# A hybrid decoder block on eight Trainium2 cores: the gates turned by transposes, twelve products and the maximum's turn moved, two weight splits moved

## The chip, the cores and the metric

The kernel runs on all 8 cores of one Trainium2 chip. Every core executes the same program on its own window of the input. The metric is the device time in microseconds of the slowest core.

## The reference, cut to what matters

One layer: a norm, one input projection, three groups of heads that each gate their result, one output projection, a residual and a final norm.

```python
hn = rms_norm(x, norm_g)                       # x: (1, 1024, 1024)
proj = hn @ w_in                               # three groups of columns
# 6 gated-DeltaNet heads: causal convolution of 4 taps, SiLU, l2 norm, then per chunk
g_log = -exp(gdn_a_log) * softplus(g_a + gdn_dt_bias);  beta = sigmoid(g_b)
t_mat = strict_lower((k * beta) @ k.T * decay) + eye   # inverted by a triangular solve
s = s * exp(g_last) + k_c.T @ v_new                    # the state, chunk by chunk
# 6 mLSTM heads: matrix memory with a running maximum m that steadies the exponentials
m_new = maximum(b_last + m, max(log_end))
h = num / maximum(abs(den), exp(-m));  h_ml = rms_norm(h * sigmoid(m_o)) * silu(m_z)
# 4 heads of cross-attention into 256 memory tokens
o_mem = softmax(q_x @ k_mem.T * D ** -0.5) @ v_mem * silu(x_z)
out = rms_norm(x + concat(o_gdn, h_ml, o_mem) @ w_out, final_norm_g)
```

All heads have width 128, the mixing width is 2048, and everything is float32.

## The kernel before, in words

**What a core computes.** Each core puts out 128 rows. Its window has 1024 tokens in 8 chunks of 128 (`NC`), and its own rows are the last chunk (`OWN`). For the recurrent heads it needs keys, values and gates of the whole window, for the rest only the own chunk.

**Products in three terms.** Activations and weights are split into a high part, rounded to fp32r, and a low part, the rest. One product of float32 is three TensorE products, high by high, high by low and low by high (`TERMS` = 3), for each of the 8 steps of the contraction (`KT`). The high part of a weight slot (256 columns, 1 MB) is made by ScalarE in one copy of 128x2048 (`split_hi`, L787 to L794). The low part is made by VectorE in four quarters of 128x512, each a subtraction (`lo_quarters`, L1129 to L1140); `split_lo(s)` makes all up to slot `s`, `spare` makes some at a fixed place of the program. SyncE issues the slots' transfers into a ring of four places as these come free; four late slots of the output projection have places of their own (`xn_raw`).

**Order of the work.** Each engine runs one program written in order; engines meet at semaphores. The head of the program, on TensorE from L1867: 12 warming transposes; for each step k the gate products (`gates`, L1839, 48 rows: 24 gates from the weights' high part, 24 from its low part, which have to be added) and the first half of the first keys (`first_keys(0, k)`); the sums of squares of x (L1875, 8 products with two columns, for 1/rms); the gates turned from rows to tokens (L1881, 8 products with 24 columns by a 48x24 matrix `pick` of zeros and ones, which adds the two halves at the same time; GpSimd makes `pick` at L677 to L681); two products that spread 1/rms over the partitions as a row (L1887, called the 1/rms product below; ScalarE copies its result to `r_row`, L770); and the second half of the first keys. VectorE forms the operand of that product, `r_diag`, and then multiplies the turned gates by 1/rms (L1213).

Then `keys(0)` (L1914) turns the keys of head 0, once ScalarE has put out their SiLU (L878); before that come three taps of the convolution on VectorE (L1248). Independent products are laid between the dependent steps: `project(upto)` issues products of the input projection or of the memory's keys and values until its count of ticks is reached, so the numbers in its calls set how many products stand between two steps. A line of TensorE in the profile thus names the shape of the product, L1764 or L1770, and not its place.

The running maximum is a scan on VectorE over rows (`m_rows`, L1311). TensorE turns it back to tokens in 16 transposes of 6 rows (L1963); it is followed by `m_diag` (L1967), `values(0)` and the second of two `table_sums`. VectorE splits slot 5 between the scan and its reading of the turned maximum, and slot 9 (L1534) behind the first block inverses; the transfer of slot 9 is issued behind the last product of slot 5 and these inverses.

Then come six heads, h = 0 to 5. VectorE's part of the start of a head is `blocks(h, ...)` (L1524): it finishes the head before (L1454), may split weights (`spare`, L1547), inverts the 16x16 blocks (`inverted`, L1476 to L1500; its input `b_pairs` comes by a transfer), and takes the next keys and their taps (L1234, L1248).

The last head is followed by a chain of 8 steps, one for each chunk, each with an `rhs` on VectorE. The last mLSTM head runs beside it: TensorE turns it (`m_turn`, L2000), ScalarE copies it and takes an exponential and a sigmoid (`m_first`, L974 to L982), and TensorE goes on (`m_pairs`, L2004). The turned head outputs, the mixed heads, get their high part from ScalarE (`turned_hi`, L1003 to L1007) and feed the output projection, whose weights are the slots from `FIRST_OUT`; `LATE` is `FIRST_OUT` + 4, so `LATE + 3` is the last slot.

## Time and profile before

| | |
|---|---|
| median of 3 runs | 549.23 us (547.53 to 585.25) |
| profiled execution | 549.04 us |
| its span, slowest core (core 6) | 547.3 us |
| spans of the 8 cores | 540.0 to 547.3 us |
| TensorE busy | 516.9 us, 94% |
| VectorE busy | 393.0 us, 72% |
| ScalarE busy | 318.0 us, 58% |
| GpSimd busy | 35.0 us, 6% |
| moved by DMA | 55.46 MB |

The span runs from the first to the last recorded instruction of a core; the time of the execution is a little longer. Busy times overlap. Each row of a timeline has the start, the busy time, the engine and line, the instruction, and in brackets the idle time ahead of it with what ended that; a row may stand for several instructions (x8). The columns of a window are its length, then busy us (and instructions) of TensorE's products, its weight loads, VectorE, ScalarE and GpSimd, then TensorE's granted clock, the busy share of the DMA engines and GB/s.

### The profile page before, as it was taken

The page shows a single profiled execution, that of the slowest core. Times are in us where ns is not written, and L with a number is a line of the kernel's source. Part 1 is how long each engine was busy: PE and PEld are TensorE (multiplying, and loading weights), DVE is VectorE, ACT ScalarE, POOL GpSimd, SP SyncE. Part 2 cuts the span into 40 slices and gives each one's busy share as a digit, 9 for nine tenths or more (in the row PEclk, how much of TensorE's full clock was granted, in tenths as well). Part 3 has the DMA queues.
Part 4 walks back from the last instruction along what each step waited for, and adds up shares of the span by engine and source line. Part 5 has one row for each costly group of instructions (what it writes and reads, how often), then busy time and mean ns, then how long its engine had stood idle before and what let it go on. Part 6 is the DMA issues. An engine that isn't in the chain of part 4 may idle for free.

```text
span 547.3 us, 11690 instructions; the slowest of 8 cores (540.0 to 547.3 us)
## 1 busy us (share of the span) xinstructions
PE 516.9 (94%) x4780; PEld 471.5 (86%) x4780; DVE 393.0 (72%) x967; ACT 318.0 (58%) x667; POOL 35.0 (6%) x58
## 2 busy tenths in 40 slices
PE   4999999999999998999999999999998999998895
PEld 2677989889998888998889988899987899997884
DVE  3989896487376895776565869657769757787784
ACT  4978974356395528734186662469442857574722
POOL 3011100000010001100010100001000101000001
PEclk9999989999999999999999999999999999999999
DMA  8962235606004342002220231400423300454701
GB/s 195 349 236 78 78 90 180 213 2 232 1 1 157 90 129 110 1 2 87 86 80 1 77 117 59 156 1 2 154 88 95 148 1 1 138 190 156 230 1 40
DMA packets 25574, 55.46 MB, mean 101 GB/s; under 512 B 13616, under 2 KB 18480, under 8 KB 20528
## 3 DMA queue, kind: packets, MB, share of 16 engines
q1 hardware_dynamic: 25376, 54.44, 30.6%
q8 instruction: 38, 0.62, 0.5%
q10 hardware_dynamic: 144, 0.26, 0.1%
q14 instruction: 16, 0.13, 0.1%
HBM read 53.39 MB, written 1.31 MB: 100 GB/s over the span
## 4 chain that ended last, share of the span: by engine, by line
PE 55%; DVE 17%; ACT 13%; DMA 8%; issue 5%; POOLq 0%; SPq 0%; POOL 0%; DVEq 0%
PE ps L1770 28%; PE ps L1764 10%; DVE w_lo L1140 3%; ACT w_hi L794 2%; ACT gu_hi L784 2%; DVE kc L1248 2%; DMA xn_raw<-in_w_out 2%; PE ps L2208 2%; DMA b_pairs<-cut 2%; PE ps L1785 2%; DMA w_raw<-in_w_in 2%; DMA w_raw<-in_w_mem_kv 1%; PE ps L2221 1%; PE ps L1839 1%; PE ps L1926 1%
## 5 line engine op out<-in xcount | busy, mean ns | idle before, releaser
L1770 PE MATMUL ps<-w_hi,xn 128*128 128x256 f32 x1024 | 211.8, 293 | 3.3 <-DVE w_lo L1140 1.8
L1770 PEld LDWEIGHTS ps<-w_hi,xn 128*128 128x128 f32 x1024 | 164.9, 190 | 5.5 <-DVE w_lo L1140 2.2
L1770 PE MATMUL ps<-w_lo,xn 128*128 128x256 f32 x512 | 148.3, 290 | 0.0
L1764 PE MATMUL ps<-xn,w_hi 128*128 128x512 f32 x384 | 122.0, 398 | 1.0 <-DVE w_lo L1140 1.0
L1140 DVE TENSOR_TENSOR w_lo<-w_raw,w_hi 128x512 fp32r<-128x512 f32 x156 | 101.6, 681 | 7.1 <-ACT w_hi L794 5.1
L1770 PEld LDWEIGHTS ps<-w_lo,xn 128*128 128x128 f32 x512 | 97.4, 190 | 0.4
L1764 PEld LDWEIGHTS ps<-xn,w_hi 128*128 128x128 f32 x384 | 71.5, 190 | 17.1 <-DVE w_lo L1140 1.9
L1764 PE MATMUL ps<-xn,w_lo 128*128 128x512 f32 x192 | 75.6, 394 | 0.0
L794 ACT ACTIVATE w_hi<-w_raw 128x2048 fp32r<-128x2048 f32 x38 | 72.1, 1915 | 4.3 <-DMA w_raw<-in_w_mem_kv 3.7
L1764 PEld LDWEIGHTS ps<-xn,w_lo 128*128 128x128 f32 x192 | 36.3, 189 | 7.5
L1700 DVE TENSOR_SCALAR zed<-ps,sm 128x128 f32<-128x128 f32 x48 | 16.8, 349 | 31.1 <-PE ps L2208 30.7
L830 ACT ACTIVATE kend<-ps,wend 128x128 f32<-128x128 f32 x42 | 15.2, 362 | 30.5 <-PE ps L1770 30.5
L824 ACT ACTIVATE own<-ps,rstd_tiles 128x256 f32<-128x256 f32 x16 | 7.6, 474 | 31.7 <-PE ps L1770 31.7
L1234 DVE TENSOR_TENSOR raw<-ps,r_row 128x512 f32<-128x512 f32 x24 | 16.3, 684 | 13.1 <-PE ps L1764 10.5
L1248 DVE SCALAR_TENSOR_TENSOR kc<-raw,first,kc 128x1024 f32<-128x1024 f32 x18 | 23.1, 1284 | 1.9 <-ACT kc L873 1.4
L1693 DVE SCALAR_TENSOR_TENSOR rhs<-ps,tab,vc 128x128 f32<-128x128 f32 x42 | 14.6, 347 | 13.2 <-PE ps L2202 13.1
L1248 DVE SCALAR_TENSOR_TENSOR vc<-raw,first,vc 128x1024 f32<-128x1024 f32 x18 | 23.0, 1277 | 1.2 <-ACT vc L873 1.1
L1711 DVE SCALAR_TENSOR_TENSOR state<-state,tab,ps 128x128 f32<-128x128 f32 x36 | 12.5, 346 | 12.9 <-PE ps L2221 12.4
L992 ACT ACTIVATE mnd<-ps,tab 128x129 f32<-128x129 f32 x6 | 2.2, 370 | 31.2 <-PE ps L2009 31.2
L2208 PE MATMUL ps<-rhs,minv_t 128*128 128x128 f32 x84 | 17.2, 285 | 1.9 <-DVE rhs L1693 1.6
L708 POOL TENSOR_TENSOR sm<-sm,minus_half 128x1 f32<-128x1 f32 x6 | 7.1, 1191 | 184.0 <-DVE sm L1421 184.0
L873 ACT ACTIVATE kc<-raw,first 128x1024 f32<-128x1024 f32 x6 | 6.9, 1152 | 19.8 <-DVE raw L1234 19.8
(356 smaller groups left out, 1019.1 us busy)
## 6 DMA issues: line engine op xcount, KB each, us to landing
w_raw<-in_w_in SPq DMA_DIRECT2D x30, 1024.0 KB, 6.0
w_raw<-in_w_mem_kv SPq DMA_DIRECT2D x4, 1024.0 KB, 10.7
w_raw<-in_w_out SPq DMA_DIRECT2D x4, 1024.0 KB, 6.6
xn_raw<-in_w_out SPq DMA_DIRECT2D x4, 1024.0 KB, 9.3
x_in<-in_xt SPq DMA_DIRECT2D x7, 512.0 KB, 11.7
w_raw<-in_w_in SPq DMA_DIRECT2D x2, 512.0 KB, 10.5
mem_raw<-in_mem_t SPq DMA_DIRECT2D x1, 1024.0 KB, 10.9
mem_tok<-in_mem SPq DMA_DIRECT2D x2, 512.0 KB, 18.0
```

The costliest lines, as they stand in the source:

```text
L784: ins = act.activation((gu_his[h % 2] if h else gu_hi_0)[:, c, :], upper[:, :], ACT.Copy, scale=g_hi[:, c:c + 1].bitcast(F32))
L794: act.activation(high_of(s)[:, :, cols], src, ACT.Copy).then_inc(w_hi_done, 1)
L830: act.activation(kend[:, part % 2, :], ps[:, bank, 0:P], ACT.Copy, scale=wend[:, n, part:part + 1])
L1140: ins = dve.tensor_tensor(low, raw_part, high_of(s)[at].bitcast(F32), ALU.subtract)
L1234: dve.tensor_tensor(raw[:, b, LEAD + half * HALF:LEAD + (half + 1) * HALF], ps[:, i % 2 if n else FIRST_BANKS[i], :], r_row[:, cols], ALU. ...
L1248: ins = dve.scalar_tensor_tensor(out=dst, in0=raw[:, b, FIRST + tap:FIRST + tap + SEQ], scalar=params[:, col:col + 1], in1=dst, op0=ALU.mu ...
L1693: dve.scalar_tensor_tensor(out=rhs[:, c % 2, :], in0=ps[:, 2, 0:P], scalar=tab[:, h, T_NE, c:c + 1], in1=vc[:, c, :], op0=ALU.mult, op1=AL ...
L1700: dve.tensor_scalar(zed[:, c % 2, :], ps[:, 3, 0:P], sm[:, late_row(h) if c < OWN else weight_row(h), c:c + 1], None, ALU.mult)\
L1711: ins = dve.scalar_tensor_tensor(out=state[:, :], in0=state[:, :], scalar=tab[:, h, T_L, c:c + 1], in1=ps[:, 6, 0:P], op0=ALU.mult, op1=AL ...
L1764: return pe.matmul(dst, (wh, wh, wl)[term][:, k, :], (xh, xl, xh)[term][:, k, :], start=(j == 0), stop=(j == UNIT - 1))
L1770: return pe.matmul(dst, (xh, xh, xl)[term][:, k, :], (wh, wl, wh)[term][:, k, :], start=(j == 0), stop=(j == UNIT - 1))
L2208: pe.matmul(ps[:, 3, 0:P], minv_t[:, c, :], vc[:, 0, :] if c == 0 else rhs[:, c % 2, :], start=True, stop=True).then_inc(S["g_y"], 1)
```

## The change: transposes for the gates, and five things moved

What it does, part by part:

1. `pick` is gone, with the three GpSimd instructions that made it. TensorE no longer waits for the second signal of the constants.
2. The gates are turned by 8 transposes of 48 rows, whose results lie side by side (48 columns a chunk, 384 in all). VectorE copies one half, adds the other, then multiplies by 1/rms: three instructions of 192 columns for one.
3. `first_keys(1, 0)` and `first_keys(1, 1)`, 12 products of 512 columns, stand between the sums of squares and the gate transposes. Before, 6 of them stood between the gates and the 1/rms product, 6 behind it.
4. 12 products of 256 columns move from behind `values(0)` to ahead of the turn of the maximum, so that the turn and `values(0)` both come 12 products later; the 8 between them stay, and the later counts are as they were.
5. `spare` in `blocks`: most quarters, 4 in odd heads and 0 in even ones, now 4 in all but h = 2. For h = 1 to 3 nothing changes; for h = 4, four quarters come ahead of the block inverses.
6. On ScalarE `m_first` of the last mLSTM head comes ahead of the last slot's `split_hi`.

```diff
@@ GpSimd
-            pool.tensor_copy(later_r[:, :], later[:, :])
-            chain.done(pool.affine_select(out=pick[:, :], in_=ones[0:2 * GATES, 0:GATES], compare_op=ALU.not_equal, fill=0.0,
-                                          base=0, pattern=[[-1, GATES]], channel_multiplier=1))
-            chain.done(pool.affine_select(out=pick[:, :], in_=pick[:, :], compare_op=ALU.not_equal, fill=0.0,
-                                          base=-GATES, pattern=[[-1, GATES]], channel_multiplier=1))
-            pool.tensor_tensor(pick[:, :], ones[0:2 * GATES, 0:GATES], pick[:, :], ALU.subtract).then_inc(S["consts"], 1)
+            pool.tensor_copy(later_r[:, :], later[:, :]).then_inc(S["consts"], 1)
@@ ScalarE, last head
                     split_hi(LATE + 2)
+                    m_first(h, ALL_UNITS)
                     split_hi(LATE + 3)
-                    m_first(h, ALL_UNITS)
@@ VectorE, head of the program
-            chain.done(dve.tensor_tensor(gt[:, :, :, :].rearrange("p c g r -> p c (g r)"),
-                                         ps[:, 1, 0:NC * GATES].rearrange("p (c n) -> p c n", c=NC),
-                                         over(rstd_tiles[:, 0:NC], GATES), ALU.mult))
+            both = ps[:, 1, 0:2 * NC * GATES].rearrange("p (c two n) -> p c two n", c=NC, two=2)
+            turned_gates = gt[:, :, :, :].rearrange("p c g r -> p c (g r)")
+            chain.done(dve.tensor_copy(turned_gates, both[:, :, 0, :]))
+            chain.done(dve.tensor_tensor(turned_gates, turned_gates, both[:, :, 1, :], ALU.add))
+            chain.done(dve.tensor_tensor(turned_gates, turned_gates, over(rstd_tiles[:, 0:NC], GATES), ALU.mult))
@@ VectorE, blocks
                 if h < GH - 1:
-                    spare(cum, "vt", "d1", 4 * (h % 2))
+                    spare(cum, "vt", "d1", 0 if h == 2 else 4)
@@ TensorE, head of the program
             mm.then_inc(S["x_ss"], 1)
+            first_keys(1, 0)
+            first_keys(1, 1)
             pe.wait_ge(S["unit_out"], 2)
-            pe.wait_ge(S["consts"], 2)
             for c in range(NC):
-                mm = pe.matmul(ps[:, 1, c * GATES:(c + 1) * GATES], gz[:, c * P:(c + 1) * P], pick[:, :], start=(c == 0),
-                               stop=(c == NC - 1), skip_group_check=True)
+                mm = pe.transpose(ps[:, 1, 2 * c * GATES:2 * (c + 1) * GATES], gz[:, c * P:(c + 1) * P],
+                                  ident[0:2 * GATES, 0:2 * GATES])
             mm.then_inc(S["gate_turned"], 1)
-            first_keys(1, 0)
             for half in range(2):
                 pe.wait_ge(S["x_diag"], half + 1)
...
-            for k in range(1, KT):
+            for k in range(2, KT):
                 first_keys(1, k)
@@ TensorE, maximum
             rows_of(i_t)
-            project(done + 108)
+            project(done + 120)
             pe.wait_ge(S["gate_m"], 1)
...
-            project(done + 116)
+            project(done + 128)
             values(0)
```

How TensorE's order changes in the head of the program, before (`x8` stands for eight instructions in a row; L1764 is a product of the first keys):

```order
L1875 MATMUL ps<-ones,acc 128x2 x8
L1881 MATMUL ps<-pick,gz 128x24 x8
L1764 MATMUL ps<-xn,w_hi 128x512 x2
L1764 MATMUL ps<-xn,w_lo 128x512
L1764 MATMUL ps<-xn,w_hi 128x512 x2
L1764 MATMUL ps<-xn,w_lo 128x512
L1887 MATMUL ps<-r_diag,ones 128x512 x2
L1764 MATMUL ps<-xn,w_hi 128x512 x2
```

and after, where these lines are L1760, L1871, L1878 and L1883:

```order
L1871 MATMUL ps<-ones,acc 128x2 x8
L1760 MATMUL ps<-xn,w_hi 128x512 x2
L1760 MATMUL ps<-xn,w_lo 128x512
L1760 MATMUL ps<-xn,w_hi 128x512 x2
L1760 MATMUL ps<-xn,w_lo 128x512
L1760 MATMUL ps<-xn,w_hi 128x512 x2
L1760 MATMUL ps<-xn,w_lo 128x512
L1760 MATMUL ps<-xn,w_hi 128x512 x2
L1760 MATMUL ps<-xn,w_lo 128x512
L1878 MATMUL ps<-ident,gz 128x48 x8
L1883 MATMUL ps<-r_diag,ones 128x512 x2
```

The gates are turned behind 12 large products, and nothing stands any more between them and the 1/rms product. On VectorE the end of head 3 and the start of the blocks of h = 4, before (`w_lo` are the quarters, `b_inv` and `block_step` the inverses, `kc_113` the next head's keys under their taps):

```order
L1454 SCALAR_TENSOR_TENSOR own<-og,sm,own 128x128
L1476 COPY b_inv<-block_ident 64x256
L1234 TENSOR_TENSOR raw<-ps,r_row 128x512
L1486 TENSOR_TENSOR block_step<-b_pairs,b_inv 64x14
...
L1248 SCALAR_TENSOR_TENSOR kc_113<-raw,first,kc_113 128x1024 x3
L1234 TENSOR_TENSOR raw<-ps,r_row 128x512
L1140 TENSOR_TENSOR w_lo<-w_raw,w_hi 128x512 x4
L1519 TENSOR_TENSOR odd<-by_rows,half_of 128x256
```

and after:

```order
L1450 SCALAR_TENSOR_TENSOR own<-og,sm,own 128x128
L1134 TENSOR_TENSOR w_lo<-w_raw,w_hi 128x512 x4
L1472 COPY b_inv<-block_ident 64x256
L1230 TENSOR_TENSOR raw<-ps,r_row 128x512
L1482 TENSOR_TENSOR block_step<-b_pairs,b_inv 64x14
...
L1244 SCALAR_TENSOR_TENSOR kc_112<-raw,first,kc_112 128x1024 x3
L1230 TENSOR_TENSOR raw<-ps,r_row 128x512
L1515 TENSOR_TENSOR odd<-by_rows,half_of 128x256
```

The four quarters have moved from behind the three taps to ahead of the inverses. ScalarE beside the last chain, before (`xn<-xn_raw` is the last slot's split, `mkq` to `own` are `m_first`, `mx_hi` the mixed heads):

```order
L794 ACTIVATE w_hi<-w_raw 128x2048
L794 ACTIVATE xn<-xn_raw 128x8x256
L977 ACTIVATE mkq<-ps 128x256
L978 ACT_TABLE_LOAD
L978 ACTIVATE mdm<-ps 128x128
L982 ACT_TABLE_LOAD
L982 ACTIVATE own<-own 128x128
L1007 ACTIVATE mx_hi<-ps,first 128x128 x2
```

and after:

```order
L788 ACTIVATE w_hi<-w_raw 128x2048
L971 ACTIVATE mkq<-ps 128x256
L972 ACT_TABLE_LOAD
L972 ACTIVATE mdm<-ps 128x128
L976 ACT_TABLE_LOAD
L976 ACTIVATE own<-own 128x128
L788 ACTIVATE xn<-xn_raw 128x8x256
L1001 ACTIVATE mx_hi<-ps,first 128x128 x2
```

The split has moved from ahead of the copy to behind the sigmoid.

## Rows read from the trace of the kernel before

**Rows 1.** The cores: span and mean granted clock

```profile
core 2: 546.0 us, clock 0.989
...
core 6: 547.3 us, clock 0.996
core 7: 542.9 us, clock 0.991
```

**Rows 2.** Windows, core 6: busy us of each engine, PEclk, DMA share, GB/s

```profile
50.00:69.00 19.00, 18.75 (x155) 17.95 (x153) 17.47 (x36) 17.79 (x43) 3.99 (x4) 1.00 0.30 109
69.00:76.00 7.00, 5.98 (x43) 5.59 (x42) 6.93 (x15) 4.84 (x10) 0.96 (x1) 0.76 0.55 169
85.00:120.00 35.00, 35.00 (x269) 30.96 (x268) 21.94 (x53) 17.61 (x24) 0.00 (x0) 1.00 0.40 125
...
360.00:440.00 80.00, 75.87 (x723) 69.27 (x723) 55.95 (x144) 46.35 (x104) 4.26 (x4) 1.00 0.25 84
```

**Rows 3.** Timeline, core 6, ScalarE then VectorE: start, us, instruction, [idle before <-releaser]

```profile
38.76 1.91 ACT L794 ACTIVATE w_hi<-w_raw 128x2048 fp32r<-128x2048 f32 x1 [3.72 <-DMA w_raw<-in_w_mem_kv]
...
48.34 1.06 ACT L878 ACTIVATE kc<-kc 128x1024 f32<-128x1024 f32 x1 [1.19 <-DVE kc L1248]
...
37.68 0.35 DVE L1213 TENSOR_TENSOR gt<-ps,rstd_tiles 128x192 f32<-128x192 f32 x1
...
41.26 0.69 DVE L1234 TENSOR_TENSOR raw<-ps,r_row 128x512 f32<-128x512 f32 x1 [2.24 <-ACT r_row L770]
```

**Rows 4.** Timeline, core 6, TensorE, 30 to 80

```profile
33.95 1.96 PE L1881 MATMUL ps<-pick,gz 48*128 48x24 f32 x16
...
37.31 1.88 PE L1887 MATMUL ps<-r_diag,ones 128*128 128x512 f32 x4
...
49.45 1.09 PE L1914 MATMUL ps<-ident,kc 128*128 128x128 f32 x8 [0.69 <-ACT kc L878]
...
68.69 0.28 PE L1770 MATMUL ps<-w_hi,mem_hi 128*128 128x256 f32 x1
...
68.92 0.28 PE L1770 MATMUL ps<-w_hi,mem_lo 128*128 128x256 f32 x1
70.22 1.15 PE L1963 MATMUL ps<-ident,m_rows 6*128 6x6 f32 x16 [1.02 <-DVE m_rows L1311]
```

**Rows 5.** Timeline, core 6, ScalarE then TensorE, 80 to 100

```profile
92.06 1.92 ACT L794 ACTIVATE w_hi<-w_raw 128x2048 fp32r<-128x2048 f32 x1 [0.59 <-DMA w_raw<-in_w_in]
...
96.84 0.63 PE L1764 MATMUL ps<-xn,w_hi 128*128 128x512 f32 x2
```

**Rows 6.** Core 4: timeline of ScalarE, and a window

```profile
41.30 0.60 ACT L770 ACTIVATE r_row<-ps 128x512 f32<-128x512 f32 x1 [1.42 <-PE ps L1887]
...
35.00:41.00 6.00, 6.00 (x17) 4.53 (x18) 3.69 (x8) 2.03 (x3) 1.52 (x1) 0.50 0.18 76
```

**Rows 7.** Timeline, core 6, head 4: VectorE, then TensorE

```profile
402.60 0.17 DVE L1486 TENSOR_TENSOR block_step<-b_pairs,b_inv 64x14 f32<-64x14 f32 x1 [2.59 <-DMA b_pairs<-cut]
...
415.47 2.49 DVE L1140 TENSOR_TENSOR w_lo<-w_raw,w_hi 128x512 fp32r<-128x512 f32 x4
...
418.01 0.39 PE L1770 MATMUL ps<-w_hi,xn 128*128 128x256 f32 x1 [1.81 <-DVE w_lo L1140]
```

**Rows 8.** Timeline, core 2, TensorE: head 4, and the last chain

```profile
415.70 0.39 PE L1770 MATMUL ps<-w_hi,xn 128*128 128x256 f32 x1 [0.77 <-DVE w_lo L1140]
...
518.79 0.49 PE L2004 MATMUL ps<-mkq 128*128 128x128 f32 x2 [2.78 <-ACT mdm L978]
```

**Rows 9.** Timeline, core 6, ScalarE then TensorE, 508 to 545

```profile
516.22 1.92 ACT L794 ACTIVATE xn<-xn_raw 128x2048 fp32r<-128x2048 f32 x1 [2.87 <-DMA xn_raw<-in_w_out]
...
521.53 0.61 ACT L1007 ACTIVATE mx_hi<-ps,first 128x128 fp32r<-128x128 f32 x2
...
515.04 0.27 PE L2000 MATMUL ps<-ident,own 128*128 128x128 f32 x1
...
520.05 0.49 PE L2004 MATMUL ps<-mkq 128*128 128x128 f32 x2 [1.71 <-ACT mdm L978]
```

More of the change, by code:

```diff
@@ L322, in build @@
         minus_half = sb("minus_half", [P, 16])
-        pick = sb("pick", [2 * GATES, GATES])
         gcol = sb("gcol", [P, 4])
```

## The prediction

> **What bounds the kernel now.** I looked first at the list of cores [rows 1]: the time is that of the slowest, core 6 with a span of 547.3 us. Core 2 stands at 546.0, core 7 at 542.9. So a gain counts only if core 2 gets it as well as core 6. Then the windows of core 6 [rows 2]: TensorE is busy 18.75 of 19 us from 50 to 69 and 35.00 of 35 from 85 to 120. It is the bound, and what can go are its waits and the time that it spends at 1.2 GHz. From 69 to 76 its granted clock is 0.76 on average: 7 us times 0.24 is 1.7 us of full clock lost.
>
> Third, the timelines of the places that the change touches. At the start [rows 3] ScalarE waits 3.72 us for the weights of slot 4, splits them (38.76 to 40.7) and only then copies the row of 1/rms, for which VectorE waits 2.24 us. From there the chain runs through the first keys' taps to their SiLU (48.34 + 1.06 = 49.40). TensorE is ready earlier and waits 0.69 us to turn the keys at 49.45 [rows 4]. So on core 6 a weight transfer, ScalarE and VectorE set the start, not TensorE. At the running maximum TensorE waits 1.02 us for the scan [rows 4], and the low clock follows right behind. In the fourth head (h = 4) it waits 1.81 us for a low part of weights [rows 7], on core 2 0.77 [rows 8]. At the end it waits 1.71 us for an exponential [rows 9], on core 2 2.78 [rows 8]; the exponential stands behind the split of the last slot, which waits 2.87 us for its transfer [rows 9].
>
> **Gate transposes, and 12 products ahead of them.** Before, 8 products in 16 passes took 1.96 us [rows 4]. Now 8 transposes stand there. The trace has none of this shape; the nearest are 16 transposes of 6 rows in 1.15 us and 8 of 128 rows in 1.09 us [rows 4], so 0.6 to 1.1 us. I take 0.8 and a gain of 1.2 us for TensorE. The twelve large products are only moved. TensorE is then ready for the keys at 49.45 - 0.69 - 1.2 = 47.6 and still gets them at 49.45: on core 6 the term is 0. A gain is excluded, since the chain ahead of the SiLU is not shorter; a loss is the price of the longer wait (rivals).
>
> The row of 1/rms must not come late. Six large products stood between 35.91 and 37.31, 0.24 us each. Now TensorE reaches the 1/rms product at 33.95 + 12 x 0.24 + 0.8 = 37.6 instead of 37.31, and its operand is ready at 37.7, where VectorE goes on to the gates [rows 3]. ScalarE takes the result after 40.6, two us later. Hidden.
>
> VectorE gets a copy and an addition of 192 columns, at 0.35 us as the row of the same size [rows 3]: 0.7 us, so the gates are set at about 39.2 instead of 38.4. Behind them stand a quarter of a split and the first keys, and these wait 2.24 us for ScalarE. That wait covers them; without it they would cost 0.7. Term 0, bounds 0 and 0.7. GpSimd loses three instructions that nobody waits for.
>
> On core 4 the tiny products came with a granted clock of 0.50 from 35 to 41, and ScalarE waited 1.42 us for the 1/rms product [rows 6]. With 2.9 us of large products between the small ones this wait should go: up to 1.4 us for such cores, 0 for core 6.
>
> **Maximum turned 12 products later.** One of these products takes 0.12 us (two of them between the starts at 68.69 and 68.92), twelve 1.43 us [rows 4]. They start at 69.04, so the maximum is turned at 70.5 instead of 70.22; VectorE splits four quarters (2.49 us, as rows 7) before it reads it, so these 0.3 us are hidden. TensorE gains the hole from 69.04 to 70.22, 1.2 us. If the clock stays at 2.4 GHz, it also gains the 1.7 of above. Bounds of the clock part 0 and 1.7; I take 1.6, since the clock is at 1.00 for 19 us before [rows 2]. Core 6: -2.8. For core 2 I take the hole alone: -1.2.
>
> What is late next: slot 9. ScalarE waits 0.59 us for its weights and splits them until 93.98, VectorE's four quarters end 2.49 later at 96.5, and TensorE begins with them at 96.84 [rows 5, 7]: 0.3 us of slack. The transfer is issued behind a product and the block inverses, so it comes earlier by less than TensorE does. I take 0.45 us back, bounds 0 and 2.8.
>
> **Split moved in the fourth head.** Four quarters (2.49 us) go from behind the key taps to ahead of the block inverses, where VectorE waits 2.59 us for a transfer anyway [rows 7]. So the inverses start as before, and what follows the taps comes 2.4 us earlier; TensorE's wait goes: -1.81 on core 6, -0.77 on core 2. If the transfer were there at once, the inverses would start up to 2.4 us later, but the same 2.4 us are gone before TensorE's next need. Bounds 0 and -1.81.
>
> **Last slot's split behind the exponential.** ScalarE's work for the last mLSTM head (from 518.14, where the split ends, to 521.6, where the mixed heads begin) is 3.5 us, the split 1.92, the mixed heads' high part 0.6 [rows 9]. It now begins when the head is turned, 515.04 + 0.31 = 515.35, and ends at 518.9; the split (data there since 516.2) ends at 520.8, the mixed heads at 521.4 instead of 522.14: -0.74. The wait for the exponential goes, but most of it comes back two us later, at the fifth step of the chain, where VectorE's rhs stands behind the mixed heads' low part. On core 2 the wait is 1.07 us longer, all of it later landing, so -1.8. In general the old order ends 5.9 us after the landing, the new one 6.05 us after the turn: a core whose transfer lands first loses the difference.
>
> **Sum.** Core 6: 547.3 - 2.8 + 0.45 - 1.81 - 0.74 = 542.4. Core 2: 546.0 - 1.2 + 0.45 - 0.77 - 1.8 = 542.7, the slowest. The profiled execution took 549.04 us, 1.7 more than its span, so 544.4 us. It lies 0.2 us from the median of the runs, 549.23.
>
> **A rule against it.** Core 6 fell to 1.2 GHz behind a wait of 1.02 us with 16 transposes after it; 1.81 us of waiting with products after it, in the fourth head, left the clock at 1.00 [rows 2]. The Trainium skill (TensorE: Matmul & The Clock Gate, Part 4: PE-mode transpose) says that a transpose does not count as work for the clock in the way a product does; the trace agrees as far as these two places go. By that rule the longer wait ahead of the eight key transposes is the next place where the clock falls, and the times are those of rivals 2 and 4.
>
> **Rivals.**
> (1) The forecast, 544.4: chance 0.45.
> (2) The clock falls once on a slow core, in the wait ahead of the keys, which grows from 0.69 to 1.9 us, or at the last chain's fifth step. Price as at the maximum [rows 2], 1.7 us: 546.1. For it: 1.02 us was enough once. Against: 1.81 us was not. Chance 0.27.
> (3) Slot 9's weights land as late as today, or later, and the start gives its 2.8 us back there: core 6 544.8, and with a landing 2 us later 546.8, time 548. For it the slack of 0.3 us; against, that its issue moves too. I give the middle, 547.2, chance 0.1.
> (4) Slower. The clock falls ahead of the keys and stays at 0.50 as long as on core 4 [rows 6], 6 us, 3.0 lost; TensorE then sets decays and maximum, the 1.6 of the maximum are not regained, and the moved wait of the last chain costs another 1.7. Core 6: 542.4 + 3.0 + 1.6 + 1.7 = 548.7, time 550.4. It is slower than before from 4.9 us of lost clock. Chance 0.08.
> (5) Slot 9 gives nothing back and the waits of the last chain shrink on all slow cores by another 2 us, as landings come earlier: 542.0, chance 0.1.
>
> **Numbers.** 2% is 11 us, about what a measurement of this kernel can tell from no change; no case reaches it on either side, so 0.96 within it and 0.02 for each side. The range is 541.5 to 548.2: it leaves out the slower case and little else.
>
> **What would show it.** Right: TensorE waits 1.2 to 2.8 us for the keys' SiLU; no wait at the maximum and a granted clock of 1.00 from 69 to 76; the table sums behind it 1 to 3 us earlier; no wait for a low part in the fourth head; no wait for the last exponential, but 1.5 to 2 us at the fifth step's rhs. Wrong: a granted clock under 1 between 49 and 56; over 1 us of waiting ahead of slot 9; the SiLU of the first keys later than now; the fourth head's inverses so late that TensorE waits for them.

## The result, and the profile after

The changed kernel takes 546.75 us (median of 10 runs, 545.86 to 576.01), the kernel before 549.42 us in the same series. The ratio is 0.9963 (0.9946 to 0.9979), so 2.0 us faster; forecast were 4.8 us and 544.4 us. In some executions, two of these ten, half of the chip runs at a lower clock for a while; the ratio leaves such executions out and the medians do not, which is why the medians are 2.7 us apart. A second series gave 0.9952 (0.9936 to 0.9968), 2.6 us. The profiled execution took 545.88 us, with a span of 543.2 us.

The cores of the changed kernel:

```profile
core 0: 543.2 us, clock 0.995
...
core 3: 543.0 us, clock 0.993
...
core 6: 541.2 us, clock 0.996
core 7: 541.1 us, clock 0.993
```

The slowest core before, core 6 with 547.3 [rows 1], is now in the middle, and cores 0 and 3 are last. The mean of the eight spans fell from 543.5 to 541.1 us, and two cores went up, core 3 from 540.5 and core 5 from 540.2 to 541.9. That is the first thing to see: which core is last changed, and the forecast followed core 6.

Windows of core 3 after, columns as in [rows 2]:

```profile
69.00:76.00 7.00, 7.00 (x66) 6.80 (x65) 6.89 (x16) 6.06 (x14) 0.96 (x1) 1.00 0.51 164
514.00:517.00 3.00, 1.10 (x10) 0.90 (x8) 1.01 (x5) 2.18 (x3) 0.00 (x0) 1.00 0.03 5
517.00:523.00 6.00, 5.87 (x37) 5.87 (x38) 4.02 (x10) 0.37 (x1) 0.00 (x0) 0.72 0.00 0
```

Behind the maximum TensorE is busy for the whole 7 us at a clock of 1.00, where core 6 had 5.98 us and 0.76 [rows 2]. At the end of the program the clock now falls instead, to 0.72 in the mean of six microseconds, behind a stretch in which TensorE was busy for 1.10 of 3 us.

TensorE's timeline after, core 3 (the gate transposes, the first key transposes, the scores of the cross-attention, the fifth step of the last chain):

```profile
36.50 0.70 PE L1878 MATMUL ps<-ident,gz 48*128 48x48 f32 x8
...
49.06 1.09 PE L1910 MATMUL ps<-ident,kc 128*128 128x128 f32 x8 [1.76 <-ACT kc L872]
...
92.50 1.99 PE L1980 MATMUL ps<-memk,xqt 128*128 128x256 f32 x8 [0.79 <-ACT xqt L956]
...
517.13 0.49 PE L2204 MATMUL ps<-rhs,minv_t 128*128 128x128 f32 x2 [2.03 <-DVE rhs L1689]
```

The transposes take 0.70 us; 0.8 was taken. The wait ahead of the keys is 1.76 us here (0.12 to 2.77 over the cores). TensorE has a new wait, 0.79 us for the turned queries, and the wait at the fifth step is 2.03 to 2.05 us on every core. On core 7 the wait ahead of the keys was 2.77 us, and the clock fell behind it:

```profile
45.00:48.00 3.00, 0.67 (x3) 0.21 (x2) 2.90 (x5) 1.80 (x2) 0.00 (x0) 1.00 0.43 104
48.00:52.00 4.00, 3.55 (x18) 3.56 (x19) 3.90 (x9) 3.90 (x12) 1.91 (x1) 0.59 0.44 184
```

Behind the waits stand ScalarE, VectorE and SyncE. After, core 3, ScalarE (slot 9's split; the last slot's split), VectorE (the mixed heads' low part), then SyncE's issues ahead of h = 4:

```profile
90.05 1.92 ACT L788 ACTIVATE w_hi<-w_raw 128x2048 fp32r<-128x2048 f32 x1 [1.66 <-DMA w_raw<-in_w_in]
...
513.77 1.90 ACT L788 ACTIVATE xn<-xn_raw 128x2048 fp32r<-128x2048 f32 x1
...
516.21 0.61 DVE L1434 SCALAR_TENSOR_TENSOR mx_lo<-ps,first,mx_hi 128x128 fp32r<-128x128 f32 x2 [1.99 <-ACT mx_hi L1001]
...
394.11 0.38 SPq L619 DMA_DIRECT2D cut<-by_rows  x1
397.81 0.46 SPq L623 DMA_DIRECT2D b_pairs<-cut  x1
```

Slot 9 is waited for 1.66 us (before 0.59 on core 6, [rows 5], and not at all on core 3), and the queries' copy stands behind its split. The last two rows are the block pairs of h = 4, which go out to memory (`cut`) and come back (`b_pairs`); the second transfer is issued when the first has landed, here 3.70 us later. Nothing in the change touches these transfers, and yet before it was 2.19 us on core 3:

```profile
393.36 0.38 SPq L620 DMA_DIRECT2D cut<-by_rows  x1
395.55 0.46 SPq L624 DMA_DIRECT2D b_pairs<-cut  x1
```

Core 6 was not typical of the kernel before, either. Core 2, at the same two places as in [rows 4]:

```profile
50.03 1.04 PE L1914 MATMUL ps<-ident,kc 128*128 128x128 f32 x8
...
69.81 1.15 PE L1963 MATMUL ps<-ident,m_rows 6*128 6x6 f32 x16 [0.69 <-DVE m_rows L1311]
```

Core 6 alone waited for the first keys (0.69 us); on the seven others TensorE came last there. At the maximum the eight cores waited 0.18 to 1.04 us, and only cores 0, 5 and 6 as much as 1 us.

To read all cores at once, the execution was cut into eight stages at TensorE instructions that every kernel has, and the stages averaged over the eight cores. Times are us: K up to the first key transposes, G on to the first table sums, M on to the second, X on to the scores of the cross-attention, H on to the values of h = 4, F on to the values of h = 5, L on to the turn of the last mLSTM head, E on to the core's end. Behind them stand the mean and the longest span, and on how many of the eight cores the granted clock fell between 31 and 42 us / behind the wait for the first keys / at the maximum / in stage E; the last column is the ratio to the kernel before.

```
            K     G     M      X     H      F     L     E     mean  max   low clock ratio
before     49.65 5.36  21.31 16.50 299.52 74.97 44.20 32.05  543.5 547.3  6/0/2/2
changed    48.16 5.86  20.25 16.78 299.71 73.90 44.22 32.22  541.1 543.2  2/1/0/3  0.9963
u_head     49.95 5.52  20.26 16.88 299.59 73.38 44.22 32.00  541.8 543.9  4/0/0/2  0.9937
u_max      49.29 6.11  21.78 16.49 299.92 74.01 44.17 32.27  544.0 546.6  0/3/4/3  0.9990
u_h4       49.13 6.11  20.24 16.70 299.98 76.85 44.18 32.22  545.4 547.4  0/3/0/3  1.0009
u_tail     49.45 5.95  20.25 17.02 300.03 74.38 44.18 32.42  543.7 551.5  3/2/0/3  0.9984
p_warm     48.44 5.84  20.26 16.59 299.67 73.41 44.20 32.55  541.0 542.4  2/1/0/4  0.9928
b_warm4    49.51 5.64  21.57 16.50 299.48 77.22 44.21 31.67  545.8 549.5  3/1/3/2  1.0028
t_mix      48.55 5.72  20.27 16.99 299.60 74.12 44.18 29.78  539.2 540.8  1/0/0/0  0.9905
t_row      48.97 5.86  20.26 16.95 299.60 73.99 44.17 32.57  542.4 545.7  0/1/0/4  0.9959
best       48.27 5.85  20.26 16.70 299.65 73.44 44.20 29.84  538.2 540.0  1/1/0/0  0.9895
pick_mix   49.47 5.45  20.25 16.57 299.43 73.40 44.19 29.71  538.5 540.8  7/0/0/0  0.9920
keys_back  48.42 5.55  20.27 16.69 299.84 73.42 44.18 29.84  538.2 540.0  3/0/0/0  0.9889
xqt_first  48.41 5.98  20.25 16.49 301.41 73.47 44.19 29.84  540.0 543.0  1/2/0/0  0.9919
chg_again  48.70 5.96  20.24 16.90 299.65 74.19 44.20 32.01  541.9 545.2  1/2/0/2  0.9952
warm_again 48.87 5.95  20.25 16.72 299.43 73.42 44.18 32.33  541.1 543.8  0/2/0/3  0.9924
only_max   50.14 5.40  20.24 16.69 299.86 74.80 44.22 31.98  543.3 546.7  6/0/0/1  0.9968
only_tail  49.53 5.42  21.73 16.51 299.83 74.90 44.21 32.12  544.2 547.1  5/0/3/3  1.0010
```

Some stages repeat to 0.03 to 0.15 us (M with part 4, F with part 5 and the longer stream, E in `t_mix` and `best`), so such a table tells more than the ratios, whose intervals are 0.15 to 0.25% to each side (0.8 to 1.3 us). K and E scatter by the landings and the clock.

### The profile page after: what moved, and what is told of

Same layout as the page of the kernel before. It is cut to its first block, busy times and chain, and to the rows that moved or that the text cites. A ratio compares the mean times of both kernels' runs of the same rounds, so it can differ in the third digit from the quotient of the medians.

```text
span 543.2 us, 11672 instructions; the slowest of 8 cores (538.8 to 543.2 us)
## 1 busy us (share of the span) xinstructions
PE 515.1 (95%) x4772; PEld 469.8 (86%) x4772; DVE 393.7 (72%) x969; ACT 317.8 (59%) x667; POOL 34.4 (6%) x55
## 4 chain that ended last, share of the span: by engine, by line
PE 52%; DVE 20%; ACT 15%; DMA 6%; issue 6%; POOL 0%; POOLq 0%; SPq 0%; DVEq 0%
PE ps L1766 24%; PE ps L1760 10%; DVE w_lo L1134 4%; DMA w_raw<-in_w_in 3%; ACT w_hi L788 3%; ACT gu_hi L778 2%; DVE kc L1244 2%; PE ps L2204 2%; PE ps L2078 2%; PE ps L1781 2%; PE ps L2217 2%; ACT gu_lo L770 1%; PE ps L2198 1%; DMA w_raw<-in_w_mem_kv 1%; PE ps L1922 1%
## 5 line engine op out<-in xcount | busy, mean ns | idle before, releaser
L1760 PE MATMUL ps<-xn,w_hi 128*128 128x512 f32 x384 | 122.1, 398 | 1.2 <-DVE w_lo L1134 1.2
L1760 PEld LDWEIGHTS ps<-xn,w_hi 128*128 128x128 f32 x384 | 71.4, 189 | 17.1 <-DVE w_lo L1134 2.1
L1760 PE MATMUL ps<-xn,w_lo 128*128 128x512 f32 x192 | 75.6, 394 | 0.0
L1760 PEld LDWEIGHTS ps<-xn,w_lo 128*128 128x128 f32 x192 | 36.4, 189 | 7.6
L1696 DVE TENSOR_SCALAR zed<-ps,sm 128x128 f32<-128x128 f32 x48 | 16.8, 350 | 31.9 <-PE ps L2204 31.4
L818 ACT ACTIVATE own<-ps,rstd_tiles 128x256 f32<-128x256 f32 x16 | 7.6, 473 | 31.7 <-PE ps L1766 31.7
L1781 PE MATMUL ps<-vx,kend 128*128 128x129 f32 x84 | 16.5, 278 | 2.5 <-ACT vx L825 2.3
```

Source lines behind the costliest of these rows:

```text
L1696: dve.tensor_scalar(zed[:, c % 2, :], ps[:, 3, 0:P], sm[:, late_row(h) if c < OWN else weight_row(h), c:c + 1], None, ALU.mult)\
L1760: return pe.matmul(dst, (wh, wh, wl)[term][:, k, :], (xh, xl, xh)[term][:, k, :], start=(j == 0), stop=(j == UNIT - 1))
L1781: pe.matmul(ps[:, 7, 0:P + 1], kend[:, part % 2, :], vx[:, part % 2, :], start=(part == 0), stop=(part == OWN - 1)).then_inc(S["m_fed"], 1)
```

## The experiments

**One part left out at a time.** Four kernels, each the changed one with a part undone (`u_head` is the kernel before with parts 4 to 6).

```diff
@@ u_tail
-                    m_first(h, ALL_UNITS)
                     split_hi(LATE + 3)
+                    m_first(h, ALL_UNITS)
@@ u_max
-            project(done + 120)
+            project(done + 108)
...
-            project(done + 128)
+            project(done + 116)
@@ u_h4
-                    spare(cum, "vt", "d1", 0 if h == 2 else 4)
+                    spare(cum, "vt", "d1", 4 * (h % 2))
```

> The changed kernel with part 6 undone: the last slot's split stands ahead of the last mLSTM head's copy and exponential again. Read: the stretch from the turn of the last mLSTM head to the end of the core. It was 30.1 to 33.7 us on the cores of the kernel before and 31.4 to 33.0 us on those of the changed kernel. Theory A (the part only trades a wait that hangs on the landing of the last slot for a fixed one of 2.03 us at the fifth step, behind which the clock falls on some cores all the same): the stretch is 30.1 to 33.7 us again, its mean within 0.5 us of the changed kernel's 32.1, and the time within 0.7 us of the changed kernel's, ratio to before 0.995 to 0.998. Theory B (the forecast: -0.7 to -1.8 us on slow cores): the slowest cores are 1 to 2 us later than in the changed kernel, ratio 0.998 to 1.000.

> The changed kernel with part 4 undone: the maximum is turned 12 products earlier, as before. Theory A (the hole costs 1.2 us on every core, since from the first keys' SiLU on each core had the same 27.16 us to the second table sums and has 26.0 now; the clock falls behind it on two of eight cores): 27.1 to 27.2 us from the start of the first key transposes to the second table sums on cores that wait there, 28.7 where the clock falls, and a time 1.2 to 2.8 us above the changed kernel's, less what slot 9 gives back (0.4 to 1.0 us); ratio 0.999 to 1.002. Rival: the start of this stage is set by what comes ahead of the SiLU, and slot 9 takes all of the gain back: time within 0.5 us of the changed kernel's, ratio 0.996.

> The changed kernel with part 5 undone: no quarters ahead of the block inverses of h = 4, the four stand behind the taps. Theory A: TensorE waits 0.4 to 1.8 us for the low part again in h = 4 (on seven of eight cores of the kernel before it was 0.4 to 1.0), and most of it shows in the span, since nothing waits behind it: time 0.4 to 1.0 us above the changed kernel's, ratio 0.997 to 0.998. Rival (the wait comes back at another place of the same head): the stretch from values of h = 4 to values of h = 5 is as long in both, 73.8 us, and the time the same within 0.3 us.

> The changed kernel with parts 1 to 3 undone: gates turned by products with the pick matrix, no 12 products ahead of them. Theory A (the first keys' SiLU is set by the landing of slot 4's weights, ScalarE and VectorE, and parts 1 to 3 only take the low clock between 32 and 41 us away on the cores that have it): the low clock there is back on some cores, the first key transposes start 0 to 1.4 us later on these and not on the others, mean start 48.2 to 49.7, time 0 to 1 us above the changed kernel's, ratio 0.996 to 0.998. Rival (the gain of 1.2 us of the gate transposes goes through to the end): all cores start the key transposes 1 to 1.5 us later, ratio 0.998 to 0.999. Second rival (the longer wait ahead of the keys drops the clock more than it saves): faster without parts 1 to 3 by 0.5 us or more, ratio 0.995 or less.

`u_tail`, 0.9984 (0.9967 to 1.0001): stage E has a mean of 32.42 us against 32.22. Theory A's mean holds; its time does not: the profiled execution had a core with a stage of 36 us, and the ratio is 0.002 to 0.003 above the changed kernel's and at the edge between the two theories. The part needed a run of its own (`only_tail`).

`u_max`, 0.9990 (0.9970 to 1.0009): M is 1.53 us longer, the clock falls on four cores, and X is 16.49 us on all cores, so it is part 4 that brings the wait for the queries behind slot 9. Theory A. TensorE on core 3, and its window:

```profile
69.81 1.16 PE L1959 MATMUL ps<-ident,m_rows 6*128 6x6 f32 x16 [1.02 <-DVE m_rows L1307]
...
69.00:76.00 7.00, 6.19 (x44) 6.00 (x45) 6.86 (x17) 4.80 (x10) 0.96 (x1) 0.76 0.54 164
```

`u_h4`, 1.0009 (0.9985 to 1.0033): neither theory. F is 2.95 us longer than in the changed kernel and 1.88 longer than in the kernel before, whose code it has there. On core 1, VectorE waits for the block pairs, and TensorE behind it:

```profile
399.24 0.17 DVE L1482 TENSOR_TENSOR block_step<-b_pairs,b_inv 64x14 f32<-64x14 f32 x1 [3.51 <-DMA b_pairs<-cut]
...
414.63 0.39 PE L1766 MATMUL ps<-w_hi,xn 128*128 128x256 f32 x1 [2.41 <-DVE w_lo L1134]
```

`u_head`, 0.9937 (0.9914 to 0.9960): without parts 1 to 3 the time is not longer, the second rival by its number. But its reason is not the clock ahead of the keys alone: G is 0.34 us shorter and K 1.8 us longer, which speaks for parts 1 to 3. What speaks against them is F, 73.38 against 73.90 us, a stage 350 us later. The time from the issue of `cut` to that of `b_pairs` ahead of h = 4 was 2.16 to 2.59 us on the 16 cores of the kernel before and `u_head`, and 3.46 to 5.02 us on the 32 cores of the changed kernel and the other three.

**The packet of instructions.** The profile shows that instructions come in packets by queues of their own; one of them, q8, brought 37 packets of 16 KB in the changed kernel. The DMA view of the changed kernel, core 1, from 392.4 to 394.8 in 40 slices; the transfer to `cut` was issued at 391.57:

```profile
GB/s 7 41 93 96 86 358 79 82 81 83 80 82 80 48 26 1 0 0 0 0 0 0 0 0 0 1 4 5 5 6 6 10 3 0 0 0 0 0 0 0
...
q1 hardware_dynamic: 1040, 0.07, 27.1%
q8 instruction: 1, 0.02, 3.3%
```

and of the kernel before, core 1, from 392.0 to 394.2 (issued at 392.04):

```profile
GB/s 0 0 0 0 0 0 0 0 0 0 0 0 0 0 0 0 9 45 101 113 121 118 113 112 108 108 106 76 36 25 1 0 0 0 0 0 0 0 0 0
...
q1 hardware_dynamic: 1040, 0.07, 27.3%
```

The transfer is 1040 small packets. After, one packet of instructions falls among them (the 358), and a few of the small ones come 0.6 to 1.1 us behind the rest (the 1 4 5 5 6 6 10 3). Before, that packet started 0.9 us ahead of the issue, so it is not in the view. TensorE runs 4780 products before and 4772 after: eight gate products had two passes each, a transpose has one, and each pass has its weight load, so part 2 makes the stream 16 instructions shorter and each later packet comes a little later in the program. Two kernels with no other edit tell whether that is it:

```diff
@@ p_warm, on the changed kernel
-WARM = 12
+WARM = 20
@@ b_warm4, on the kernel before
-WARM = 12
+WARM = 4
```

> The changed kernel with 20 warming transposes in place of 12. They lie in the first idle time of TensorE (4.2 us) and do nothing but put 16 instructions (8 transposes, 8 weight loads) back into TensorE's stream, as many as part 2 took out. Theory F (a 16 KB packet of instructions for TensorE falls into the 64 KB transfer of block pairs ahead of h = 4 in the changed kernel and not in the one before, because part 2 shortened the stream): from the issue of that transfer to the issue of the next one 2.2 to 2.6 us on all cores again, not 3.5 to 3.9; values of h = 4 to values of h = 5 in 73.4 us, not 73.9; time 0 to 0.8 us below the changed kernel's. Rival (the transfer is slower because of what parts 1 to 3 do to the data's places or to the landing of weights): 3.5 to 3.9 us as in the changed kernel. Head and tail are as in the changed kernel in both.

> The kernel before with 4 warming transposes in place of 12: 16 instructions fewer ahead of everything, nothing else. Theory F: the transfer of block pairs ahead of h = 4 takes 3.5 to 4.1 us on all cores, TensorE waits 1.9 to 2.4 us for the low part there (0.4 to 1.8 in the kernel before), values of h = 4 to values of h = 5 take 76 to 77.5 us (75.0 before), and the time is 1 to 2.5 us above the kernel before: ratio 1.002 to 1.004. Rival: 2.2 us and 75.0 us as before, ratio 1.000.

Theory F holds both ways, and for all runs: on the 64 cores of the eight kernels with the shorter stream the packet starts 1.0 to 2.4 us behind the issue of `cut`, on the 80 cores of the other ten 0.3 to 1.0 us ahead of it. Since the two edits touch TensorE's stream alone, the packet that they move is one of TensorE's. With the 16 instructions put back, the changed kernel has F in 73.39 to 73.43 us on all cores and a ratio of 0.9928 (0.9912 to 0.9945); SyncE on its core 3:

```profile
391.70 0.38 SPq L619 DMA_DIRECT2D cut<-by_rows  x1
393.90 0.46 SPq L623 DMA_DIRECT2D b_pairs<-cut  x1
```

With 16 taken out, the kernel before has 3.37 to 4.01 us there, F goes from 74.97 to 77.22, and the ratio is 1.0028 (1.0014 to 1.0042). Core 1:

```profile
395.81 0.38 SPq L620 DMA_DIRECT2D cut<-by_rows  x1
399.82 0.46 SPq L624 DMA_DIRECT2D b_pairs<-cut  x1
...
403.06 0.17 DVE L1486 TENSOR_TENSOR block_step<-b_pairs,b_inv 64x14 f32<-64x14 f32 x1 [4.21 <-DMA b_pairs<-cut]
...
418.43 0.39 PE L1770 MATMUL ps<-w_hi,xn 128*128 128x256 f32 x1 [2.41 <-DVE w_lo L1140]
```

That stage now reads as a table of two by two. Packet elsewhere: 74.80 to 74.97 us without part 5, 73.38 to 73.47 with it. Packet in the transfer: 76.85 and 77.22 without part 5, 73.90 to 74.38 with it.

**The tail, and ScalarE's order at the start.**

```diff
@@ t_mix
                     m_first(h, ALL_UNITS)
-                    split_hi(LATE + 3)
                     turned_hi(3)
+                    split_hi(LATE + 3)
@@ t_row
-            split_hi(4)
             row_kept(0)
+            split_hi(4)
             act.wait_ge(S["gate_set"], 1)
```

> The changed kernel with ScalarE's order m_first, high part of the mixed heads, last slot's split. Theory C (the new wait of 2.03 us at the fifth step is the mixed heads' low part on VectorE behind ScalarE's split, and it hides a fall of the clock in 11 of 32 cores): the wait goes, no granted clock under 1.00 from 514 to 526, from the turn of the last mLSTM head to the end 29.5 to 30.2 us on all cores (31.4 to 33.1 in the changed kernel); time 1.5 to 2.5 us below the changed kernel's. Rival (the last slot's low part, now later, is what TensorE waits for next): the same 31.4 us with a wait at one of the next two steps.

> The changed kernel with ScalarE copying the first half of the 1/rms row ahead of the split of slot 4. Theory D (from the 1/rms product to the SiLU the chain is ScalarE's, and it stands behind the landing of slot 4's weights): from the 1/rms product to the first key transposes 9.7 to 10.3 us on all cores (10.3 to 13.0 in the changed kernel), TensorE's wait ahead of the keys at most 0.6 us, no fall of the clock there, keys at 46.5 to 48; of this 0.5 to 1.5 us is given back at slot 9, whose transfer does not come earlier by as much. Time 0.3 to 1.5 us below the changed kernel's. Rival: slot 4's low part comes late and TensorE or the first decays wait for it, time not below the changed kernel's.

`t_mix`, 0.9905 (0.9888 to 0.9921): E is 29.6 to 30.1 us on all cores and the clock stays up; theory C. Its core 3, ScalarE and TensorE:

```profile
511.47 0.61 ACT L1001 ACTIVATE mx_hi<-ps,first 128x128 fp32r<-128x128 f32 x2
511.97 1.91 ACT L788 ACTIVATE xn<-xn_raw 128x2048 fp32r<-128x2048 f32 x1
...
513.03 0.49 PE L2204 MATMUL ps<-rhs,minv_t 128*128 128x128 f32 x2 [0.24 <-DVE rhs L1689]
```

`t_row`, 0.9959 (0.9943 to 0.9975): no gain, theory D is wrong. From the 1/rms product to the keys it takes 11.85 to 11.86 us on seven cores, where the changed kernel had 10.3 to 13.0. ScalarE on core 3:

```profile
38.83 0.60 ACT L764 ACTIVATE r_row<-ps 128x512 f32<-128x512 f32 x1 [3.55 <-PE ps L1883]
39.32 1.91 ACT L788 ACTIVATE w_hi<-w_raw 128x2048 fp32r<-128x2048 f32 x1
...
41.75 0.58 ACT L764 ACTIVATE r_row<-ps 128x512 f32<-128x512 f32 x1
```

The split now lies between the two halves of the row, and the taps need both. Theory D had looked at the first half only; the scatter of the landing is gone, the mean is not better.

**Put together.** `best` is the changed kernel with the edits of `p_warm` and `t_mix`. `pick_mix` is `u_head` with the edit of `t_mix`, `keys_back` is `best` with the 12 products back where they were, and `xqt_first` is

```diff
@@ xqt_first, on best
                 for slot in SPLITS.get(i, ()):
+                    if slot == 9:
+                        act.wait_ge(S["x_qt"], 1)
+                        act.activation(flat(xqt), ps[:, 2, :], ACT.Copy).then_inc(S["x_qc"], 1)
                     split_hi(slot)
```

> The changed kernel with 20 warming transposes (so that the instruction packet misses the transfer ahead of h = 4) and with the mixed heads' high part ahead of the last slot's split. The two gains lie in different stages, so they should add: transfer ahead of h = 4 in 2.2 to 2.8 us, values of h = 4 to values of h = 5 in 73.4 us, from the turn of the last mLSTM head to the end 29.7 us without a fall of the clock. Time 2.4 us below the kernel with 20 warming transposes alone, or 0.5 to 1 us below the one with the mixed heads first alone: 542.5 to 543.5 us, ratio 0.987 to 0.990. Rival: the slowest core is set by falls of the clock ahead of the keys and by slot 9 (0 to 1.4 us), which are still there, and the ratio stays at 0.990.

> The kernel before with parts 4 to 6 of the change and the mixed heads first: parts 1 to 3 left out, with 12 warming transposes, so that TensorE's stream is as long as in the kernel best. Theory H (parts 1 to 3 alone are worth what the first key transposes come earlier, 1.2 us in the mean, less the clock that falls ahead of them on some cores and less what slot 9 takes back): first key transposes at 49.5 to 50 us in the mean (48.4 in best), and the time 0.3 to 1.2 us above best. Rival (they are worth nothing on the slowest core): within 0.3 us of best.

> The kernel best with part 3 undone: gate transposes kept, but right behind the sums of squares, with 6 products between them and the 1/rms product and 6 behind it. Theory G (what part 3 does is to keep the clock up between the small products): a granted clock of 0.50 to 0.9 between 32 and 41 us on 3 to 6 cores again, on none or one in best, TensorE's wait ahead of the keys shorter by what it lost there, and the first key transposes 0.3 to 1.0 us later in the mean. Rival (the landing of slot 4's weights sets the keys on nearly all cores, whatever TensorE does): the mean start of the key transposes within 0.3 us of best. The time is within 0.7 us of best in both.

> The kernel best with ScalarE copying the turned queries of the cross-attention ahead of slot 9's split, not behind it. Theory S (slot 9 gives the gain back in two ways: TensorE waits for these queries behind the split, 0.4 to 0.8 us, and for the slot itself): second table sums to the scores of the cross-attention in 16.49 us on all cores (16.5 to 17.7 in the other kernels with part 4), no wait for the queries; slot 9's low part is 0 to 0.6 us later on cores whose transfer was there first. Time 0 to 0.6 us below best. Rival: what is gained at the scores is lost at slot 9 or at the probabilities just behind, and the first values of h = 1 start as late as in best.

`best` takes 542.14 us against 547.99, 0.9895 (0.9873 to 0.9917), the fastest with `keys_back`. Both stages add as expected (F 73.44, E 29.84). `pick_mix`, 0.9920 (0.9897 to 0.9943) and 543.31 us: without parts 1 to 3, 1.2 us slower at equal F and E; that fits theory H, though the two intervals overlap. `keys_back`, 0.9889 (0.9866 to 0.9913): the low clock between 31 and 42 us is back on three cores, but the keys start 0.15 us later in the mean and G is 0.3 shorter; the rival: part 3 is worth nothing. `xqt_first`, 0.9919 (0.9895 to 0.9943): X is 16.49 us on all cores and no query is waited for, but the next stage grows from 299.65 to 301.41. TensorE, core 3, where it now waits:

```profile
94.59 0.73 PE L1761 MATMUL ps<-xn,w_hi 128*128 128x512 f32 x2 [1.11 <-DVE w_lo L1135]
```

It is slot 9's own low part; the rival holds.

**Four runs on one chip, for what was open.** `chg_again` and `warm_again` are the changed kernel and `p_warm`; `only_max` and `only_tail` are the kernel before with part 4 and with part 6.

> The changed kernel itself, on the same chip and in the same rounds as the next three. If the packet of instructions costs what its stage shows, it is 0.5 to 0.8 us above warm_again; if it costs what the ratios of two calls said, 1.9 us. Ratio to before 0.995 to 0.998.

> The changed kernel with 20 warming transposes. By the stage 0.5 to 0.8 us below chg_again, ratio 0.995 to 0.997; by the earlier ratios 1.9 us below, ratio 0.992 to 0.994. Transfer ahead of h = 4 in 2.2 to 2.8 us again, 73.4 us for that head.

> The kernel before with part 4 alone. The forecast gave 1.2 us for the hole and 1.6 us for the clock where it falls, less 0.45 for slot 9. Theory M (the sum was taken on the one core where the clock falls; two or three of eight have it, and slot 9 takes 0.3 us back): from the first table sums to the scores of the cross-attention 36.8 to 37.2 us in the mean (37.8 in the kernel before), granted clock 1.00 from 69 to 76 on all cores, time 0.7 to 2 us below before, ratio 0.996 to 0.999. Forecast: 2.4 us, ratio 0.9955 or less.

> The kernel before with part 6 alone. Theory A: from the turn of the last mLSTM head to the end 32.0 us in the mean of the cores as before (32.05), 31.4 without and 33.0 with a fall of the clock behind the wait of 2.03 us; time within 0.7 us of before, ratio 0.999 to 1.001. Forecast: 0.7 to 1.8 us off the slowest cores, ratio 0.997 to 0.9985.

`chg_again` took 547.02 us, 0.9952 (0.9936 to 0.9968), `warm_again` 544.99 us, 0.9924 (0.9905 to 0.9943): the packet costs 2.0 us by the medians and 1.5 by the ratios, though F differs by 0.77 us. `only_max`, 0.9968 (0.9952 to 0.9984): 1.8 us, theory M. `only_tail`, 1.0010 (0.9996 to 1.0025): nothing, theory A.

A profile is one execution. The spans of the eight cores are known for every one; averaged over the executions that the ratios count they are, in us:

```
            executions   mean of the cores   slowest core
before          22            543.9             547.3
chg_again        8            542.0             544.3
warm_again       6            541.1             543.1
only_max         9            542.7             545.9
only_tail       10            544.2             547.7
```

The means are good to 0.1 to 0.25 us, the slowest cores to 0.2 to 0.3. By `chg_again` against `warm_again` the packet costs 0.9 us in the mean of the cores, about what stage F shows (0.8), and 1.2 on the slowest. The changed kernel against `p_warm` gave 0.6, with 0.5 in stage F, and 1.1. The packet does not hit the cores alike: F took 73.7 to 75.3 us on the 16 cores of the changed kernel and 73.4 to 73.5 on the 16 of `p_warm` and `warm_again`.

## Why the prediction was off, by its steps

**The sign and the range held, the size did not.** 546.75 us lies within 541.5 to 548.2, but the change measured 2.0 us where 4.8 were forecast. The step that failed is the sum. It added up what the last two cores of one execution had to gain: its term for the tail measured nothing by itself, its term for the maximum was read off core 6 for core 2 as well, and it had no term for the shorter stream. In the mean of the cores the parts add up: 0.5 us off by parts 1 to 3 (spans of `best` against `pick_mix`), 1.2 off by part 4 (`only_max`), 1.5 off by part 5 (stage F), 0.2 on by part 6 (`only_tail`) and 0.9 on by the packet, together 2.1 where 2.0 was measured (543.9 to 542.0). That the range held owes something to luck, as two effects that the sum lacked, the head's gain and the packet's cost, went against each other.

**Not in the sum: the stream's length.** The step "gate transposes" asked what the new instructions cost and found 0 on the path. What it missed is that there are 16 fewer, and that this puts a packet of instructions into the transfer ahead of h = 4. With the 16 put back the time is 1.5 to 2.0 us less: the changed kernel is then at 0.9924 and 0.9928, 4.0 to 4.2 us below the kernel before. The Trainium skill (Runtime: NRT & Kernel Launch, Instruction fetch mechanics) says that instructions come in blocks of 256 by a DMA queue of their own and that crossing a block is mostly hidden. The trace agrees on the queue (`q8 instruction` above), and no wait of TensorE is put down to it; but a small transfer in its way took 3.4 to 5.0 us where it takes 2.2 to 2.8. That the time shows more than stage F does is for the most part the slowest core, which loses 1.2 us where the mean loses 0.9; the last 0.3 us between that and the 1.5 stay open.

**Mis-sized: the tail.** Forecast -0.74 on core 6 and -1.8 on core 2; part 6 alone measured nothing (1.0010), and the mean of stage E is 32.03 us over the four kernels with the old order and 32.25 over the nine with that of the change. The arithmetic of the step was right for a core whose last slot lands late (old order 5.9 us behind the landing, new order fixed behind the turn, 2 us of wait at the fifth step). But other cores land early: where the clock did not fall, the old order took 29.8 to 33.4 us, 31.4 in the mean, and the new one 31.5 to 32.5, 31.7 in the mean. And the step lacked the price of the wait that it kept: the clock fell behind it on 27 of 72 cores, at 1.5 us each, against 8 of 32 with the old order. With the mixed heads ahead of the split it fell on none of 40. One thing stays open: leaving part 6 out of the changed kernel (`u_tail`) kept the mean of the cores (1.9 us below the kernel before, against 2.0) but not the slowest core (1.9 against 2.9). So the part may still shorten a late core when the others are in place; its own run does not show that.

**Mis-sized: the maximum, and the cores taken for the sum.** Up to the tail core 6 had about the largest value of each term in its execution (clock lost at the maximum, 0.59 us ahead of slot 9, 1.81 us in h = 4 where the seven others had 0.39 to 0.97). Taking its terms away leaves core 6 short and another core last. For core 2 the prediction took the same hole of 1.2 us, but it waited 0.69 us there, and its stage M went from 20.94 to 20.26 us. In the mean, the maximum is worth 1.35 us of stage M (21.60 to 20.25), of which the clock is 0.6 (it fell on 12 of 32 cores without part 4 and on none of 112 with it, at 1.6 us each) and the hole the rest, less 0.28 in X. On core 6 itself the step held: M and X went from 39.5 to 37.0 us.

**Slot 9: about right in size, not in form.** 0.28 us in the mean of the kernels with part 4, up to 1.4 us on a late core (`t_row`), against 0.45 taken. The prediction put it at TensorE's products with the slot's low part; it comes at the queries' copy behind the split. In the changed kernel three cores wait over 1 us for slot 9 (1.24 to 1.66), one of the prediction's own signs of being wrong.

**The fourth head: right in kind, low in size.** Part 5 takes 1.3 to 1.6 us off stage F with the packet elsewhere (74.9 to 73.4 in the mean), against 1.81 on core 6 and 0.77 on core 2. With the packet in the transfer it takes 2.5 to 3.3 us, so about half of what part 5 does in the changed kernel is to cover what part 2 caused.

**The head: a gain that the sum took as 0.** The prediction excluded a gain on core 6, as the keys wait for ScalarE there, and the sum took 0. But that was so on core 6 alone; on the seven others TensorE came last. Over all kernels but `keys_back`, parts 1 to 3 bring the keys from 49.71 to 48.75 us in the mean and make stage G 0.46 longer, so 0.5 us are left at the first table sums. The low clock that part 3 was credited with removing does go on most cores (31 of 48 without parts 1 to 3, 11 of 88 with them), but `keys_back`, which has it on three of eight, is no slower. That ScalarE waits for slot 4 there in any case fits this. A longer wait ahead of the keys does drop the clock: on 18 of 88 cores with parts 1 to 3, on one of 48 without.

**The rivals.** Rival 3 adds 1.7 to 546.8 and has 548 where it should have 548.5, which bears on nothing here. Rival 2, the clock falling on a slow core ahead of the keys or at the fifth step, is what the trace shows on four of eight cores; it was given 0.27 and 546.1 us. What the Trainium skill says of transposes (TensorE: Matmul & The Clock Gate, Part 4: PE-mode transpose) can't be the whole reason: in the tail and in h = 4 products stand behind the wait, not transposes, and the clock fell on 27 of 72 and on 9 of 16 cores.

## What to carry to other kernels

Work out a change for the mean of all cores and for what makes a core late, not for the core that was last in one execution. Before a wait is credited to a change, look at it on all cores. Put a price on every wait of one to two microseconds of TensorE beyond its length. When a small transfer stands on the path, an edit anywhere ahead that changes the number of an engine's instructions can move a packet of instructions into it; a few warming transposes more or less are a cheap test of that.

## What the hardware showed that was not expected

- One 16 KB packet of TensorE's instructions (0.02 MB in the rows) in the middle of a transfer of 1040 packets and 64 KB delays a few of these: it takes 3.4 to 5.0 us from issue to issue, on all 64 cores of the eight kernels whose stream is 16 instructions shorter; in the other ten, with the packet ahead of the transfer, it took 2.2 to 2.8 us.
- The same wait does not always drop the clock. Behind 2.03 us in the tail it fell on 27 of 72 cores, behind 1.6 to 2.4 us in h = 4 (`u_h4`, `b_warm4`) on 9 of 16. At the maximum, with 16 small transposes behind the wait, it fell on 12 of the 16 cores that waited 1.0 us and on none of the 16 that waited less (0.06 to 0.93). It cost 1.5 to 1.6 us in the tail and at the maximum. What decides among equal waits was not found.
